# A hybrid decoder layer on eight cores: key cache rows stored from SBUF, fewer scratch replicas and tanh gates

### What is the reference?

```python
h = rms_norm(x, norm_pre)
q, k, v, g_att, c_a, c_b, g_conv = split(h @ w_in)
att = attend(q, k, v)              # distances 0,d,..,window for (128,1), (512,4), (2048,16), plus relative bias
u = c_a * sigmoid(c_b)
c = depthwise_causal_conv(concat([conv_prefix, u]), conv_dw_w, conv_dw_b)
c = silu(layer_norm(c)) @ conv_pw_w + conv_pw_b
mix = concat([att * silu(g_att), c * silu(g_conv)])
y = x + rms_norm(mix @ w_out, norm_post)
# outputs: y, the last 30 rows of u_pad, and the caches; for the samples
kv_s = concat([cache_kv, new_kv], axis=1)[:, 4:]     # the old cache moved up by four rows
```

### What was edited?

- The scratch for the bias tables has 16 shifted rows for each head instead of 128, is written once straight from SBUF, and earlier; a head's Tt is read by eight DMAs of 16 partitions.
- The copies in DRAM take the values of all rows, but of the keys only those that the sample attention doesn't load (12 of every 16 rows of the first 1536); they are cut into 92 smaller copies, seven for each head and the last eight in the output projection.
- The keys that the sample attention needs are loaded in fp32 on SyncE's queue into two buffers, stored from there into the output, and cast to bf16 by GpSimd. A tile of the first 1536 rows takes its rows group by group.
- The attention of the samples has one softmax step for each batch instead of three; rings become shorter (two kb, three vb, four weight buffers).
- The gates of the attention and the GLU are computed from tanh(x/2) on ScalarE and a multiply-add on VectorE; factors of 0.5 go into other operations.
- Fence fA no longer waits for the stores of the new keys and values; fB does.
- Three row tiles begin the output projection before the second half of w_out is needed, instead of two, with the banks dealt out in pairs.

```diff
...
-    gs_d = nc.dram_tensor("gscr", [12, 128, GP], F32).ap()
-    gs0_d = nc.dram_tensor("gscr0", [12, GP], F32).ap()
+    gs_d = nc.dram_tensor("gscr", [12, 16, GP], F32).ap()
...
     place[0] = o_Hc
-    kb = [tile(f"kb{i}", 1536, BF16) for i in range(3)]
-    vb = [tile(f"vb{i}", 1536, BF16) for i in range(5)]
-    kts = [tile(f"kts{i}", 1536, BF16).rearrange("p (h k) -> p h k", h=12) for i in range(2)]
-    pts = [tile(f"pts{i}", 240, BF16) for i in range(2)]
+    kf32 = [tile(f"kf32_{i}", 1536) for i in range(2)]
+    kb = [tile(f"kb{i}", 1536, BF16) for i in range(2)]
+    vb = [tile(f"vb{i}", 1536, BF16) for i in range(3)]
+    kts = [tile("kts0", 1536, BF16).rearrange("p (h k) -> p h k", h=12)]
+    pts = [tile(f"pts{i}", 384, BF16) for i in range(2)]
...
-    bg = [(b, r0, nr) for b in range(4) for (r0, nr) in [(128 * q, 128) for q in range(15)] + [(1920, 112), (2032, 12)]]
+    bg = []
+    for b in range(4):
+        vs = [(b, "v", r0, nr) for (r0, nr) in [(128 * q, 128) for q in range(15)] + [(1920, 112), (2032, 12)]]
+        ks = [(b, "k", r0, 16) for r0 in range(0, 1536, 256)]
+        for n_, x in enumerate(vs):
+            bg.append(x)
+            if n_ % 3 == 1:
+                bg.append(ks.pop(0))
...
                 s = proj("g", W["g"], "o", 30 + c0, n, b, last=(c0 == 1024), c0=c0, i=i, hd=hd, out_free=B.sg)
                 s.out = a_ev.next()
-                s.need = bank(b, s.out)
-                D.sg = s.out
+                s.sg = D.sg = v_ev.next()
+                s.need = bank(b, s.sg)
...
-            s = add("cload", what=what, b=b, ct=ct, hT_free=hT_read[0])
-            s.i, s.need = (kr if what == 0 else vr).next()
-            s.load = (d_kb if what == 0 else d_vb)[s.i].next()
-            TL[(what, b, ct)] = s
+            s = add("kload", b=b, ct=ct, hT_free=hT_read[0])
+            s.i, s.need = fr.next()
+            s.load = d_kf[s.i].next()
+            s.j, s.kb_free = kr.next()
+            s.k = p_kb.next()
+            s.store = [d_ko[s.i].next() for _ in range(2 if ct == 0 else 1)][-1]
+            fr.freed[s.i] = (s.k, s.store)
+            TL[(0, b, ct)] = s
         return f
 
...
+            s = add("cexp", b=b, ss=sc.ss, hT_free=hT_read[0])
             s.pi, s.pneed = ptr.next()
-            s.bias = [v_sps.next() for _ in range(2 if new else 1)][-1]
-            s.pts = [a_pts.next() for _ in range(2 if new else 1)][-1]
-            score_free[q % 2] = (s.pts,)
-            ch.e = s
+            s.bias = [v_sps.next() for _ in range(2)][-1]
+            s.pts = [a_pts.next() for _ in range(2)][-1]
+            sc.free = (s.pts,)
+            TL[(3, b)] = s
         return f
...
             tables()
+        if it == 6:
+            table_rows()
...
     for hd in range(12):
         ps = rest0 if hd == 0 else proj_steps(hd)[1]
-        weave(ps, prev, 5)
+        weave(ps, prev, 7)
...
     hT_read[0] = pe_proj.now()
+    wring = Ring(4)
+    w4_free = wfree[4]
...
-    fA = fence(a_ev, a_vb, a_kst, v_ev, v_vb, v_kst, v_ksm, pe_kvt, pe_vb, pe_s, pe_nd, v_mix, v_s, a_P, *d_kv, *d_ks)
+    fA = fence(a_ev, a_vb, v_ev, v_vb, pe_kvt, pe_vb, pe_s, pe_nd, v_mix, v_s, a_P)
     conv1 = c_proj(0) + [c_Dg(0)] + c_proj(1)
-    weave(conv1, prev + fins, 2)
-    fB = fence(a_acc, v_acc, v_rec, v_mix, pe_nd, pe_s, v_s, a_P)
+    weave(conv1, prev + fins)
+    fB = fence(a_kst, v_kst, v_ksm, *d_kv, *d_ks, a_acc, v_acc, v_rec, v_mix, pe_nd, pe_s, v_s, a_P)
...
     for q in range(4):
-        side2.insert(12 + 9 * q, wo_job(0, q))
+        side2.insert(20 + 22 * q, wo_job(0, q))
...
-    weave(conv2[:n1], side2[:last_load + 1], len(bg))
+    weave(conv2[:n1], side2[:last_load + 1])
     weave([wo1, *conv2[n1:]], side2[last_load + 1:])
...
+    OT[2] = Step("o", b={})
     o_mm(0, 0)
     o_mm(1, 0)
+    o_mm(2, 0)
+    o2 = OT[2]
+    copy_some(len(bg))
     o_mm(0, 1)
     o_fin(0)
+    OT[2].b, OT[2].s4 = o2.b, o2.s4
     o_mm(1, 1)
     o_fin(1)
-    for tt in range(2, 9):
+    o_mm(2, 1)
+    o_fin(2)
+    for tt in range(3, 9):
         o_mm(tt, 0)
         o_mm(tt, 1)
...
-                b, r0, nr = s.at
-                h.dma_start(out=kvs_d[b, r0:r0 + nr, :], in_=ckv_d[b, 4 + r0:4 + r0 + nr, :]).then_inc(s.done[0], 16)
+                b, part, r0, nr = s.at
+                if part == "v":
+                    h.dma_start(out=kvs_d[b, r0:r0 + nr, 1536:3072], in_=ckv_d[b, 4 + r0:4 + r0 + nr, 1536:3072]).then_inc(s.done[0], 16)
+                else:
+                    rows = [[16 * 3072, 16], [3072, 12], [1, 1536]]
+                    h.dma_start(out=bass.AP(kvs_d.tensor, (b * 2048 + r0) * 3072, rows),
+                                in_=bass.AP(ckv_d.tensor, (b * 2048 + r0 + 4) * 3072, rows)).then_inc(s.done[0], 16)
...
-                h.dma_start(out=gs0_d, in_=gfull[0:12].rearrange("p a b -> p (a b)")).then_inc(s.done0[0], 16)
-                e.wait_ge(s.done0)
-                h.dma_start(out=bass.AP(gs_d.tensor, 0, [[GP, 128], [128 * GP, 12], [1, GP]]),
-                            in_=bass.AP(gs0_d.tensor, 0, [[0, 128], [GP, 12], [1, GP]])).then_inc(s.done[0], 16)
+                h.dma_start(out=gs_d, in_=gfull[0:12].rearrange("p a b -> p (a b)").unsqueeze(1).broadcast_to([12, 16, GP])).then_inc(s.done[0], 16)
             elif s.kind == "T":
                 e.wait_ge(s.gs)
                 e.wait_all(s.Tfree)
-                h.dma_start(out=Tt[s.i], in_=bass.AP(gs_d.tensor, s.hd * 128 * GP + 127, [[GP - 1, 128], [383, 3], [1, 256]])).then_inc(s.load[0], 16)
+                for a in range(8):
+                    h.dma_start(out=Tt[s.i][16 * a:16 * a + 16], in_=bass.AP(gs_d.tensor, s.hd * 16 * GP + 127 - 16 * a, [[GP - 1, 16], [383, 3], [1, 256]])).then_inc(s.load[0], 16)
...
+            elif s.kind == "kload":
+                rows = [[16 * 3072, 32], [3072, 4]] if s.ct < 3 else [[3072, 128]]
+                r0 = s.b * 2048 + (512 * s.ct if s.ct < 3 else 1536 + 128 * (s.ct - 3))
+                e.wait_ge(s.hT_free)
+                e.wait_all(s.need)
+                h.dma_start(out=kf32[s.i], in_=bass.AP(ckv_d.tensor, r0 * 3072, rows + [[1, 1536]])).then_inc(s.load[0], 16)
+            elif s.kind == "ctile":
+                s = s.kl
+                rows = [[16 * 3072, 32], [3072, 4]] if s.ct < 3 else [[3072, 128]]
+                r0 = s.b * 2048 + (512 * s.ct if s.ct < 3 else 1536 + 128 * (s.ct - 3))
+                e.wait_ge(s.load)
+                if s.ct == 0:
+                    for (g0, ng) in ((1, 28), (29, 3)):
+                        h.dma_start(out=bass.AP(kvs_d.tensor, (r0 + 16 * g0 - 4) * 3072, [[16 * 3072, ng], [3072, 4], [1, 1536]]),
+                                    in_=kf32[s.i][4 * g0:4 * g0 + 4 * ng, :]).then_inc(s.store[0], 16)
+                else:
+                    h.dma_start(out=bass.AP(kvs_d.tensor, (r0 - 4) * 3072, rows + [[1, 1536]]), in_=kf32[s.i]).then_inc(s.store[0], 16)
...
-                h.activation(sig[:, s.c0:s.c0 + s.n], bk(s.b)[:, 0:s.n], AF.Sigmoid).then_inc(s.out[0], 1)
+                h.activation(sig[:, s.c0:s.c0 + s.n], bk(s.b)[:, 0:s.n], AF.Tanh, scale=0.5).then_inc(s.out[0], 1)
...
-                h.activation(sg[s.i][:, s.c0:s.c0 + s.n] if s.c0 < 1024 else sgs_all[:, s.hd, :], bk(s.b)[:, 0:s.n], AF.Silu).then_inc(s.out[0], 1)
+                h.activation(sg[s.i][:, s.c0:s.c0 + s.n] if s.c0 < 1024 else sgs_all[:, s.hd, :], bk(s.b)[:, 0:s.n], AF.Tanh, scale=0.5).then_inc(s.out[0], 1)
...
-                h.activation(pts[s.pi][:, 0:n], bk(4)[:, s.o:s.o + n], AF.Exp).then_inc(s.pts[0], 1)
-                if s.new:
-                    h.activation(pts[s.pi][0:16, n:n + 48], bk(4)[0:16, s.o + n:s.o + n + 48], AF.Exp).then_inc(s.pts[0], 1)
+                h.activation(pts[s.pi][:, 0:336], bk(4)[:, 0:336], AF.Exp).then_inc(s.pts[0], 1)
+                h.activation(pts[s.pi][0:16, 336:384], bk(4)[0:16, 336:384], AF.Exp).then_inc(s.pts[0], 1)
...
+            elif s.kind == "g":
+                e.wait_ge(s.out)
+                v = sg[s.i][:, s.c0:s.c0 + s.n] if s.c0 < 1024 else sgs_all[:, s.hd, :]
+                h.scalar_tensor_tensor(v, v, 1.0, bk(s.b)[:, 0:s.n], ALU.add, ALU.mult).then_inc(s.sg[0], 1)
...
-            elif s.kind == "cload":
+            elif s.kind == "kload":
+                e.wait_ge(s.load)
+                e.wait_all(s.kb_free)
+                h.tensor_copy(kb[s.j], kf32[s.i]).then_inc(s.k[0], 1)
+            elif s.kind == "vload":
                 e.wait_ge(s.hT_free)
                 e.wait_all(s.need)
                 r0 = s.b * 2048 + (512 * s.ct if s.ct < 3 else 1536 + 128 * (s.ct - 3))
-                rows = [[3072, 4], [16 * 3072, 32]] if s.ct < 3 else [[3072, 128]]
-                h.dma_start(out=(kb if s.what == 0 else vb)[s.i],
-                            in_=bass.AP(ckv_d.tensor, r0 * 3072 + 1536 * s.what, rows + [[1, 1536]])).then_inc(s.load[0], 16)
+                rows = [[16 * 3072, 32], [3072, 4]] if s.ct < 3 else [[3072, 128]]
```

(208 more changed lines are left out.)

25 lines of the change are left out of this document (13 added, 12 removed).

### What does the profiler show before the change?

One profiled execution on the slowest core, in us unless ns is written; L12 is line 12 of the kernel. 1 busy time (PEld: TensorE's weight loads), 2 busy tenths in 40 slices (PEclk: granted clock), 3 DMA queues, 4 the chain that ended last, 5 costly groups with the idle time before them and its releaser, 6 DMA issues.

```text
span 1427.1 us, 21824 instructions; the slowest of 8 cores (1396.9 to 1427.1 us)
## 1 busy us (share of the span) xinstructions
PE 1182.4 (83%) x8358; PEld 661.4 (46%) x8358; DVE 603.8 (42%) x1060; ACT 401.5 (28%) x736; POOL 117.4 (8%) x161
## 2 busy tenths in 40 slices
PE   2978699999999998989899998667866886587996
PEld 2744345454555555454555555334433444353442
DVE  4641125353536463554635463446221255231434
ACT  5541122232332324142423324231111035111111
POOL 3530000000000000000000000100100111110000
PEclk9979787889999999999999999779978887698999
DMA  8979999999999999999999886972699953994442
GB/s 262 251 148 145 165 183 163 175 178 180 180 171 183 169 186 173 168 194 152 193 167 187 155 146 150 186 126 60 106 180 149 166 85 54 124 144 124 154 171 96
DMA packets 54096, 226.45 MB, mean 159 GB/s; under 512 B 14526, under 2 KB 20670, under 8 KB 47451
## 3 DMA queue, kind: packets, MB, share of 16 engines
q1 hardware_dynamic: 22830, 160.22, 51.1%
q0 software_dynamic: 30672, 62.44, 32.4%
q10 hardware_dynamic: 493, 2.40, 0.6%
HBM read 265.94 MB, written 129.19 MB: 277 GB/s over the span
## 4 chain that ended last, share of the span: by engine, by line
PE 63%; DMA 13%; ACT 7%; another core or an unknown queue 6%; DVE 6%; issue 4%; POOL 0%; DVEq 0%; ACTq 0%; SPq 0%; POOLq 0%
PE bank L1191 39%; PE bank L1356 8%; DMA kb<-ckv 4%; DMA woutb<-wout 3%; PE bank L1243 3%; PE bank L1293 2%; PE bank L1306 2%; PE bank L1274 2%; PE bank L1307 2%; DMA wbf<-win 2%; DVE bank L1617 1%; ACT L1455 1%; DMA xt<-xc 1%; PE bank L1282 1%
## 5 line engine op out<-in xcount | busy, mean ns | idle before, releaser
L1191 PE MATMUL bank<-hTo,wbf 128*128 128x512 bf16 (+2 forms) x3008 | 494.1, 317 | 24.2 <-ACT sig L1388 11.6
L1191 PEld LDWEIGHTS bank<-hTo,wbf 128*128 128x128 bf16 x3008 | 228.3, 100 | 268.9 <-issue 93.1
L1191 PE MATMUL bank<-hTc,wbf 128*128 128x512 bf16 x768 | 181.6, 394 | 7.8 <-DVE ks_all L1587 5.1
L1191 PEld LDWEIGHTS bank<-hTc,wbf 128*128 128x128 bf16 x768 | 75.5, 101 | 101.0 <-issue 33.2
L1306 PE MATMUL bank<-Pt,Vb 128*128 128x64 bf16 (+2 forms) x456 | 76.8, 244 | 49.5 <-ACT Pt L1453 36.6
L1617 DVE SCALAR_TENSOR_TENSOR bank<-bank,Tt 128x256 f32<-128x256 f32 (+1 forms) x252 | 76.8, 361 | 84.9 <-PE bank L1293 68.0
L1316 PE MATMUL bank<-identb,kb 128*128 128x128 bf16 x336 | 33.5, 243 | 72.3 <-DMA kb<-ckv 41.8
L1705 POOL DMA_DIRECT2D wbf<-win x60 | 32.2, 540 | 737.0 <-PE bank L1191 737.0
L1644 DVE COPY kts<-bank 128x512 bf16<-128x512 bf16 x84 | 33.5, 421 | 136.3 <-PE bank L1316 136.0
L1591 DVE COPY vf<-bank 128x512 f32<-128x512 f32 (+1 forms) x36 | 18.6, 519 | 155.5 <-ACT vT L1432 155.5
L1632 DVE RECIPROCAL ad<-ad 128x256 f32<-128x256 f32 x48 | 83.6, 1742 | 0.0
(11 more groups left out here) (146 smaller groups left out, 1333.3 us busy)
## 6 DMA issues: line engine op xcount, KB each, us to landing
kvs<-ckv SPq DMA_DIRECT2D x60, 1536.0 KB, 41.0
wbf<-win POOLq DMA_DIRECT2D x60, 512.0 KB, 23.7
kvo<-kst SPq DMA_DIRECT2D x48, 256.0 KB, 14.7
kb<-ckv POOLq DMA_DIRECT2D x28, 384.0 KB, 13.5
vb<-ckv POOLq DMA_DIRECT2D x28, 384.0 KB, 20.5
xt<-xo SPq DMA_DIRECT2D x8, 1024.0 KB, 8.4
xt<-xc SPq DMA_DIRECT2D x8, 1024.0 KB, 6.2
xr<-xo SPq DMA_DIRECT2D x8, 1024.0 KB, 6.8
```

Of the source, the lines that this page charges most:

```text
L1191: ins = h.matmul(bk(s.b)[:, 0:s.n], wbf[s.w.j][:, k, :], (hTc if s.src == "c" else hTo)[:, k, s.t0:s.t0 + s.n], start=(k == 0), stop=(k == ...
```

### How long did it take before?

| what | us |
|---|---|
| median of 3 runs | 1435.32 |
| lowest to highest | 1432.7 to 1436.66 |
| the profiled execution's own time | 1428.7 |
| span of its slowest core | 1427.1 |
| spans of the eight cores | 1396.9 to 1427.1 |
| TensorE busy in the span | 1182.4 (83%) |
| DMA: moved by the core | 226.45 MB, mean 159 GB/s |

### What happened to the run time?

The kernel now needs 3.3% more time.

| | before | after |
|---|---|---|
| median, us | 1435.99 | 1481.58 |
| lowest run, us | 1432.7 | 1478.39 |
| ratio, 95% interval | | 1.033 (1.029 to 1.037) |

The change makes the kernel 3.3% slower. Medians are over all executions, and ratios leave out those in which one die ran at a lower granted clock; of the experiment with the gates' projections moved three of four were of that kind, and its time is that of the fourth.

The account below looks back on a forecast made before the run. TensorE was taken to set the pace in the heads, DMA around them. Gains of 15, 12, 9 and 6 us, less 10 us in the sample attention: 1435 - 42 + 10 = 1403 us, range 1362 to 1444 us.

Parts of the forecast that it names:

- The sign: Whole kernel: faster by over 0.3% with a chance of 0.74, within 0.3% with 0.07, slower with 0.19.
- the price of a multiply: Heads: VectorE's new multiply-add holds the bank and gives back some 3 us of the saved table loads.
- the tanh gates in the heads: All twelve heads: tanh and exp share a table, so ScalarE's loads ahead of the exponentials fall away; 9 us gained net.
- the copies that leave the sample attention: Sample attention: about 10 MB of copies, 46 us of DMA, leave the stage, set against the added key loads and stores.
- the third early row tile: Output projection: an earlier third row tile hides some 6 us of the wait for w_out.
- The smaller scratch of the bias tables, stored earlier: Start: with 16 replicas stored during normalising, the wait from table's store to first read of Tt goes; about 15 us gained.
- The fence behind the last head: Behind the last head: the 13.42 us wait for a store of new keys and values goes; 12 us gained.
- The sample attention: Sample attention: 72 us more of DMA in a stage with gaps at its start, of which 10 us lengthen the path.
- The feared other side: Sample attention: tile loads and stores run nearly one after another, all 72 us join the path, 1465 us; no separate chance.

### Why was the prediction wrong?

Forecast were 1403 us, faster; measured were 1481.58 us, 3.3% slower. The sign is wrong through two terms: the price of a multiply was sized far too small, and a wait for w_out was not seen.

- **Main cause, the tanh gates in the heads: 42 us lost, where 9 us were to be gained.** The prediction counted about 12 us over twelve heads (the 10.3 us of the eight loads that it read would make 15.4 us for twelve), as ScalarE's table loads ahead of the exponentials fall away, less 3 us for VectorE's new multiply-add holding the bank. The first part came: TensorE's wait of 12.8 us behind these loads is gone, and with Silu put back it is there again, 13.2 us. Yet the ten steps from head to head grew from 652 to 691 us. With Silu put back and the copies, the scratch and the sample attention kept as changed, they took 650 us, and the kernel 1433.7 us. The failed step is the price of the multiply: it was taken as a slightly longer hold of the bank, 3 us over all heads, and came to some 55 us (an estimate: the 42 us net and the 13.2 us of the loads), as work stands behind it on VectorE. In the head that was looked at, the multiply waits 3.21 us for a projection, and the merge of the second attention pattern, 4.1 us of work that was ready, doesn't start until it is done; behind the merge stand the last small multiply, for whose bank TensorE waits 2.48 us, and the next scores. TensorE's clock is at 0.50 for 6.8 us around that wait, where the kernel before keeps 1.00 in that head. With the projections of the gates moved ahead of V's transposes, and the multiplies kept, the ten steps took 666 us: 25 of the 39 us lost come back by order alone. How much of the loss is waiting and how much the lower clock wasn't separated; time at half clock between 320 and 800 us was 34.1 us before, 92.2 us after, 47.8 us with the projections moved.
- **Second cause, the eight copies left for the output projection: 35 us.** The prediction counted the copies that leave the sample attention as relief there, and didn't ask where they went. They are issued from 9 us after the second half of w_out on, and TensorE waits 40.0 us for w_out, where a wait of 10.1 us before had been forecast to shrink by 6 us through the third early row tile. With eight copies for each head instead of seven, and so none left, the wait was 10.1 us, the output projection took 152 instead of 188 us, and the kernel 1443.3 us. The 6 us of the third row tile didn't come even then. Each of these two causes alone undoes the gain; with both taken away the kernel took 1399.9 us, 0.979 of the kernel before. That this lies near the forecast 1403 us is chance: it holds neither the gain of the tanh gates nor that of the third row tile, and the terms below had other sizes than forecast.
- **The smaller scratch of the bias tables, stored earlier: forecast 15 us gained, measured 1.5.** The step of head 0 became 10.2 us shorter, as forecast in kind. But the store was moved ahead, among the loads of x, and the start became 8.7 us longer; with the store late again (one execution) head 0 began 8 us earlier, and its step stayed as short. The step that failed is that the store was taken as free where it was put.
- **The fence behind the last head, which no longer waits for a store of the new keys and values: forecast 12 us, measured 25 us** for the whole stretch from the last head to the first key tile. That stretch also lost table loads of the GLU and two copies; the parts weren't separated.
- **The sample attention: forecast 10 us lost, measured 13 us,** and 18 us with the two causes taken away. The chain goes from store to store of the key tiles, about 10 us each, which is right in kind. The feared other side, in which all 72 us of added DMA come onto the path (1465 us), didn't come; that its time lies near the measured one is chance. The time of the packets in the whole kernel even fell, in both queues. TensorE's wait for keys was 40.7 us after and 41.8 us before; whether the single softmax for each batch, the shorter rings or the stores cause the 13 us wasn't tried, and part of it may be the spread between executions, some 13 us over the whole kernel.

### What carries over to other kernels?

Before work is moved to another engine, look at what stands behind the new instruction in that engine's order: its price can be the wait that it imposes on ready work behind it and not its own length (here some 55 us, where 3 us had been counted), and moving its producer can give much of it back (25 of 39 us). Work taken off one stage is put into another; ask which transfer of that stage sets its start, and give the moved work to a stage that waits for another engine. A change of many parts is measured part by part: here two parts, worth 42 and 35 us, hid a gain of 2% in the rest.

### What did the runs show of the hardware that was not expected?

- TensorE's granted clock fell to 0.50 for 6.8 us in the middle of a stall of only 2.48 us, though TensorE was busy for 12.65 us of the 13.7 us before (the last 3 us with matmuls of 64 to 128 columns). With the gates' projections moved nine of ten steps had a dip of 6.8 us there too, though TensorE was never idle there for more than 1.6 us at a time; with the gates by Silu, as in the kernel before, four of ten had one, of 3.4 us. So the stall alone doesn't account for the dip, and what does is open.
- The store of 862 KB of scratch from 12 partitions, started at 28 us, made the loads of a core's own rows of x land in 11.5 us, against 8.4 us in the kernel before and 9.5 us with the store late again (medians of the slowest cores); head 0 was reached 8 us later than with the store late.
